# A decoder layer on eight cores: first three units' weights laid out by chunks of x, and a first transfer that holds x and weights together

**Profile.** One profiled execution on the slowest core, in us unless ns is written; L12 is line 12 of the kernel. 1 busy time (PEld: TensorE's weight loads), 2 busy tenths in 40 slices (PEclk: granted clock), 3 DMA queues, 4 the chain that ended last, 5 costly groups with the idle time before them and its releaser, 6 DMA issues.

```text
span 486.8 us, 6661 instructions; the slowest of 8 cores (480.0 to 486.8 us)
## 1 busy us (share of the span) xinstructions
PE 465.0 (96%) x2233; PEld 272.0 (56%) x2233; DVE 187.1 (38%) x220; ACT 181.1 (37%) x229; POOL 55.9 (11%) x73
## 2 busy tenths in 40 slices
PE   6799999999999999999999999999999999999764
PEld 5687565555655556555556587536888853333110
DVE  2994647576855624154117121861221012011202
ACT  4971257557576545035034111653233110001100
POOL 1484023132330320000000000000000000000000
PEclk9999999999999999999999999999999999999999
DMA  7999998998998999999999997999999879999993
GB/s 212 308 287 334 314 290 289 326 303 249 303 323 280 292 304 290 321 341 345 311 330 345 347 302 243 342 313 349 333 322 329 303 211 315 283 338 344 341 323 135
DMA packets 41952, 148.15 MB, mean 304 GB/s; under 512 B 4672, under 2 KB 6080, under 8 KB 41920
## 3 DMA queue, kind: packets, MB, share of 16 engines
q1 hardware_dynamic: 41056, 146.94, 93.3%
q10 hardware_dynamic: 864, 0.79, 0.6%
HBM read 147.19 MB, written 0.52 MB: 303 GB/s over the span
## 4 chain that ended last, share of the span: by engine, by line
PE 84%; SPq 7%; DMA 5%; ACT 1%; DVE 1%; issue 1%; DVEq 0%; ACTq 0%
PE bank L843 30%; PE bank L833 13%; PE bank L835 12%; PE bank L834 12%; SPq L736 7%; DMA ring_stages<-w_slabs 4%; PE bank L855 3%; PE bank L868 3%; PE bank L856 3%; PE bank L857 3%; DMA stage<-w_slabs 2%; PE bank L883 1%; PE bank L965 1%; PE bank L967 1%; PE bank L966 1%
## 5 line engine op out<-in xcount | busy, mean ns | idle before, releaser
L833 PE MATMUL bank<-act,w_hl 128*128 128x512 f32 x256 | 103.1, 403 | 4.6 <-DVE w_hl L1188 1.8
L835 PE MATMUL bank<-act,w_hl 128*128 128x512 f32 x256 | 99.9, 390 | 0.0
L834 PE MATMUL bank<-act,w_hl 128*128 128x512 f32 x256 | 99.8, 390 | 0.0
L843 PE MATMUL bank<-stage,x_own 128*64 128x512 f32 x368 | 85.1, 598 | 0.0
L833 PEld LDWEIGHTS bank<-act,w_hl 128*128 128x128 f32 x256 | 48.0, 188 | 32.8 <-issue 23.6
L835 PEld LDWEIGHTS bank<-act,w_hl 128*128 128x128 f32 x256 | 48.1, 188 | 10.4
L834 PEld LDWEIGHTS bank<-act,w_hl 128*128 128x128 f32 x256 | 48.1, 188 | 9.4 <-issue 0.2
L843 PEld LDWEIGHTS bank<-stage,x_own 128*64 128x64 f32 x368 | 24.6, 136 | 47.8 <-issue 47.8
L1173 DVE TENSOR_TENSOR w_hl<-stage,w_hl 128x1024 fp32r<-128x1024 f32 x25 | 31.1, 1248 | 38.9 <-ACT w_hl L1021 38.9
L1021 ACT CAST w_hl<-stage 128x1024 fp32r<-128x1024 f32 x25 | 26.0, 1042 | 41.9 <-PE bank L835 22.9
L1161 ACT ACTIVATE px<-bank,stage 128x512 f32<-128x512 f32 x16 | 11.0, 687 | 41.9 <-PE bank L857 41.9
(11 more groups left out here) (245 smaller groups left out, 563.5 us busy)
## 6 DMA issues: line engine op xcount, KB each, us to landing
stage<-w_slabs SPq DMA_DIRECT2D x153, 512.0 KB, 10.4
lru_stages<-w_slabs SPq DMA_DIRECT2D x33, 512.0 KB, 15.2
late_stages<-w_slabs SPq DMA_DIRECT2D x21, 512.0 KB, 18.5
ring_stages<-w_slabs SPq DMA_DIRECT2D x11, 512.0 KB, 16.3
probs_stages<-w_slabs SPq DMA_DIRECT2D x8, 512.0 KB, 14.7
tok_stage<-w_slabs SPq DMA_DIRECT2D x7, 512.0 KB, 9.9
stage<-xT SPq DMA_DIRECT2D x6, 512.0 KB, 13.7
heads_stage<-w_slabs SPq DMA_DIRECT2D x5, 512.0 KB, 14.6
```

The lines of the kernel that those rows point to most:

```text
L833: pe.matmul(dst, hi, act[:, k, 0, :], start=k == 0, stop=False)
L834: pe.matmul(dst, hi, act[:, k, 1, :], start=False, stop=False)
L835: mm = pe.matmul(dst, lo, act[:, k, 0, :], start=False, stop=k == KC - 1)
L843: mm = pe.matmul(dst[a * OWN:(a + 1) * OWN, :], own, slab[:, a * SEQ:(a + 1) * SEQ], start=k == 0, stop=last)
```

**Timings so far.**

| what | before |
|---|---|
| time, median of 3 runs | 487.44 us (486.86 to 488.52) |
| the profiled execution: time, span of its slowest core | 488.37 us, 486.8 us |
| PE busy | 465.0 us, 96% |
| DMA moved | 148.15 MB, mean 304 GB/s, 16 engines 93% busy |
| constant products (28 instructions) | 3.01 to 8.96 us |
| first transfer (x_head, 568 KB), issued, first use | 1.07, 7.16 us |
| last product of the streamed weights begins | 480.52 us |
| mean granted clock of TensorE, slowest core | 0.999 |

**Task.**

```python
h = rms_norm(x, norm_g)                       # x: 512 x 2048
proj = einsum('bsd,de->bse', h, w_in)         # w_in: 2048 x 12288, all of it float32
q, k, v, g_attn, xr, g_lru, m_attn, m_lru = split(proj)
ya = moba_attention(rms_norm(q), rms_norm(k), v) * silu(g_attn)
xr = causal_depthwise_conv(xr, conv_w, conv_b)
yb = rg_lru(xr, lru_wr, lru_br, lru_wi, lru_bi, lru_lambda) * silu(g_lru)
merged = sigmoid(m_attn) * (ya @ w_up_attn) + sigmoid(m_lru) * (yb @ w_up_lru)
x = x + merged @ w_out
pg = sigmoid(rms_norm(x, ple_norm_g) @ w_ple_gate + b_ple_gate)
out = x + (p @ w_ple) * pg
```

**Patch.** The weights of the first three units were six slabs, each half of one unit (eight chunks). They are now laid out chunk by chunk: block (k=0, unit 0), (0, 1), (0, 2), (1, 0), and so on, eight blocks in a slab. The first transfer held the columns of constants and chunks 0 and 1 of x, the second one slab of weights; now the first holds the constants, chunk 0 and four blocks, the second chunk 1 and four blocks. The products of these units follow the new layout. x and weight loads behind them are in another order, the squares of x come later on ScalarE, and WARM, the number of constant products, goes from 14 to 10 (each is two instructions).

```diff
@@ -74,7 +74,7 @@
 PE_LATE = {"rstd": 2.0, "gates": 2.5, "scores": 2.5, "probs_turn": 2.5, "q_turn": 1.5, "gl_turn": 1.5}
 SPLIT_US = 4.0
 STAGES = 12
-WARM = 14
+WARM = 10
 PIECES = {"unit": 4, "rows": PAIR, "group": 1, "v": 1}
 
 
@@ -111,11 +111,20 @@
 
 
 def make_loads(slabs):
-    loads = [("x", 0), slabs[0], ("x", 1), slabs[1], ("x", 2), slabs[2], ("x", 3), slabs[3], ("x", 4), ("x", 5), ("x", 6), slabs[4], ("x", 7), slabs[5]]
+    loads = [("x", 0), slabs[0], ("x", 1), slabs[1], ("x", 2), slabs[2], ("x", 3), ("x", 4), slabs[3], ("x", 5), slabs[4],
+             ("x", 6), slabs[5], ("x", 7)]
     return loads + slabs[6:]
 
 
-FIRST_PIECES = [(0, 0), (0, 1), (1, 0), (1, 1), (0, 2), (2, 0), (0, 3), (1, 2), (2, 1), (1, 3), (2, 2), (2, 3), (0, 4), (0, 5), (1, 4), (0, 6), (1, 5), (2, 4), (0, 7), (1, 6), (2, 5), (1, 7), (2, 6), (2, 7)]
+FIRST_BLOCKS = [(k, u) for k in range(KC) for u in range(FIRST)]
+
+
+def first_blocks(slab, j):
+
+
+    _, n, s = slab
+    at = (s * FIRST + n) * HALF + j * PAIR
+    return [(j * PAIR + i,) + FIRST_BLOCKS[at + i] for i in range(PAIR)]
 
 UNIT_SLABS = PAIR * len(UNITS)
 RING = [i % SPLITS for i in range(UNIT_SLABS)] + [(UNIT_SLABS + i) % 2 for i in range(XT_SLABS)]
@@ -148,12 +157,12 @@
         for i in range(XT_SLABS):
             step("act", "x_hi", i, 1.45 if i else 2.9, [("dma", "load", ("x", i))])
             step("dve", "x_lo", i, 1.66 if i else 3.0, [("act", "x_hi", i)])
-            step("act", "x_sq", i, 1.07, [("act", "x_hi", i)] + ([("dve", "x_add", max(i - 4, 1))] if i >= 4 else []), 5.0)
+            step("act", "x_sq", i, 1.07, [("act", "x_hi", i), ("act", "hi", splits[1 + i // 2]), ("act", "x_hi", min(i + 1, XT_SLABS - 1))] + ([("dve", "x_add", max(i - 4, 1))] if i >= 4 else []), 5.0)
             if i:
                 step("dve", "x_add", i, 1.27, [("act", "x_sq", i)] + ([("dve", "x_add", i - 1)] if i > 1 else [("act", "x_sq", 0)]),
                      6.0)
         step("dve", "x_own", 0, 1.25, [("dve", "x_lo", XT_SLABS - 1)], 4.0)
-        step("act", "lam", 0, 0.3, [("act", "x_hi", 0)], 8.0)
+        step("act", "lam", 0, 0.3, [("act", "hi", splits[2])], 8.0)
         step("pool", "lam", 0, 0.4, [("act", "lam", 0)])
         step("dve", "lam", 0, 0.4, [("pool", "lam", 0)], 8.0)
         step("pool", "softplus", 0, 9.0, [("dve", "lam", 0), gates_in], 5.0)
...
@@ -452,13 +462,15 @@
 W_OF = {slab: w for w, slab in enumerate(SLABS)}
 NW = len(SLABS)
 UNIT_END = {u: w for w, (kind, u, s) in enumerate(SLABS) if kind == "unit" and s == 1}
+UNIT_END.update({u: UNIT_END[FIRST - 1] for u in range(FIRST)})
 GROUP_END = {g: w for w, (kind, g, k) in enumerate(SLABS) if kind == "group" and k == CHUNKS[GROUPS[g][0]] - 1}
 ROWS_AT = {i: w for w, (kind, i, s) in enumerate(SLABS) if kind == "rows"}
 V_AT = {k: w for w, (kind, k, s) in enumerate(SLABS) if kind == "v"}
 LAST_UNIT = UNIT_END[len(UNITS) - 1]
 LAST_HALF = SLABS.index(("unit", len(UNITS) - 1, 0))
 
-W_ROW = {w: i for i, w in enumerate(w for w in range(NW) if SLABS[w][0] != "rows")}
+assert SLABS[0] == ("unit", 0, 0)
+W_ROW = {w: i for i, w in enumerate(w for w in range(1, NW) if SLABS[w][0] != "rows")}
 
 SPLIT_SLABS = [w for w in range(NW) if SLABS[w][0] in ("unit", "rows")]
 SPLIT_NO = {w: i for i, w in enumerate(SPLIT_SLABS)}
...
@@ -507,6 +519,7 @@
         ring_stages = sb("ring_stages", [P, 2 * SPLITS, SLAB])
         third_stages = ring_stages[:, 4:6, :]
         w_hi, w_lo = w_hl[:, :, 0, :], w_hl[:, :, 1, :]
+        first_x, first_w = stage[:, 0:2, 0:SEQ], stage[:, 0:2, SEQ:SLAB]
 
 
         with nc.sbuf_tensor("act", [P, KC, 2, SEQ], F32R) as act:
@@ -721,17 +734,23 @@
                         sy.wait_ge(slab_used, V_AT[KC - 1] + 1)
                 if BEFORE[i] is not None:
                     before, m = LOADS[BEFORE[i]]
-                    if before == "w":
+                    if BEFORE[i] < 2:
+                        wait_split(sy, 0)
+                        sy.wait_ge(x_split, 1)
+                        sy.wait_ge(x_squared, 1)
+                    elif before == "w":
                         wait_freed(sy, m)
                     else:
                         sy.wait_ge(x_split, m + 1)
                         sy.wait_ge(x_squared, m + 1)
                 if what == "x":
-                    src = xT[n - 1] if n else x_head
+                    src = xT[n - 1] if n else None
                 else:
-                    src = x_rows[SLABS[n][1]] if SLABS[n][0] == "rows" else w_slabs[W_ROW[n]]
+                    src = x_rows[SLABS[n][1]] if SLABS[n][0] == "rows" else w_slabs[W_ROW[n]] if n else None
                 if i == 0:
-                    sy.dma_start(head_stage[:, 0:HEAD + SLAB], x_head).then_inc(loaded[SLOT[i]], 16)
+                    sy.dma_start(head_stage[:, 0:HEAD + SLAB], x_head[:, 0:HEAD + SLAB]).then_inc(loaded[SLOT[i]], 16)
+                elif i == 1:
+                    sy.dma_start(stage[:, 1, :], x_head[:, HEAD + SLAB:]).then_inc(loaded[SLOT[i]], 16)
                 else:
                     sy.dma_start(slot(i), src).then_inc(loaded[SLOT[i]], 16)
                 if (what, n) == ("w", 2 * FIRST - 1):
@@ -825,15 +844,12 @@
 
         @block.tensor
         def _(pe):
-            def unit_chunks(dst, split, half, chunks):
-                for c in chunks:
-                    k = half * HALF + c
-                    hi = w_hi[:, split, c * P:(c + 1) * P]
-                    lo = w_lo[:, split, c * P:(c + 1) * P]
-                    pe.matmul(dst, hi, act[:, k, 0, :], start=k == 0, stop=False)
-                    pe.matmul(dst, hi, act[:, k, 1, :], start=False, stop=False)
-                    mm = pe.matmul(dst, lo, act[:, k, 0, :], start=False, stop=k == KC - 1)
-                return mm
+            def unit_chunk(dst, split, c, k):
+                hi = w_hi[:, split, c * P:(c + 1) * P]
+                lo = w_lo[:, split, c * P:(c + 1) * P]
+                pe.matmul(dst, hi, act[:, k, 0, :], start=k == 0, stop=False)
+                pe.matmul(dst, hi, act[:, k, 1, :], start=False, stop=False)
+                return pe.matmul(dst, lo, act[:, k, 0, :], start=False, stop=k == KC - 1)
 
             def group_slab(dst, slab, kind, k, last):
 
@@ -892,25 +908,23 @@
                     what, n, s = SLABS[w]
                     if w in SPLIT_NO:
                         split = RING[SPLIT_NO[w]]
-                        if w == 0 and j < PAIR:
+                        if w == 0 and j == 0:
                             pe.wait_ge(w_first_split, 1)
-                        elif w == 0 or j == 0:
+                        elif j == (PAIR if w == 0 else 0):
                             wait_split(pe, w)
                     else:
                         wait_loaded(pe, w)
                         slab = slot(LOAD_OF["w", w])
                     if what == "unit":
-                        if w == 0 and j == 0:
-                            pe.wait_ge(x_first, 1)
-                            unit_chunks(main[0][:, :], split, 0, [0])
-                            pe.wait_ge(x_split, 1)
-                            unit_chunks(main[0][:, :], split, 0, [1])
-                            continue
-                        if n < FIRST:
-                            pe.wait_ge(x_split, s * XT_SLABS // 2 + j + 1)
                         if s == 0 and j == 0 and n >= 3:
                             pe.wait_ge(unit_taken, n - 2)
-                        mm = unit_chunks(main[n % 3][:, :], split, s, range(PAIR * j, PAIR * (j + 1)))
+                        if n < FIRST:
+                            for c, k, u in first_blocks(SLABS[w], j):
+                                pe.wait_ge(x_split if k % PAIR else x_first, k // PAIR + 1)
+                                mm = unit_chunk(main[u][:, :], split, c, k)
+                        else:
+                            for c in range(PAIR * j, PAIR * (j + 1)):
+                                mm = unit_chunk(main[n % 3][:, :], split, c, s * HALF + c)
                         if j == PIECES["unit"] - 1:
                             mm.then_inc(slab_used, 1)
                     elif what == "rows":
@@ -1025,20 +1039,25 @@
                 n = LOAD_OF["x", i]
                 for c in range(PAIR):
                     k = i * PAIR + c
-                    sc.wait_ge(loaded[SLOT[n]], LOADED[n])
-                    sc.activation(act[:, k, 0, :], slot(n)[:, c * SEQ:(c + 1) * SEQ], ACT.Identity,
+                    if i == 0:
+                        sc.wait_ge(loaded[SLOT[c]], 16)
+                    else:
+                        sc.wait_ge(loaded[SLOT[n]], LOADED[n])
+                    src = first_x[:, c, :] if i == 0 else slot(n)[:, c * SEQ:(c + 1) * SEQ]
+                    sc.activation(act[:, k, 0, :], src, ACT.Identity,
                                   scale=cols[:, C_NORM + k:C_NORM + k + 1]).then_inc(x_hi_ready, 1)
-                    if k == 0:
-                        wait_loaded(sc, 0)
```

(50 more changed lines are left out.)

**Effect.** Run time stayed within half a per cent, down by 0.31%.

The changed kernel took 486.24 us (median of 12 runs, 484.37 to 488.86) beside 487.37 us of the kernel before: ratio 0.9969, interval 0.9956 to 0.9982. It is faster by 1.1 us by the medians and 1.5 us by the ratio (0.9 to 2.1 us by its interval), where 2.7 us was forecast.

A forecast was written before the change was run, and what follows sets the result against it. TensorE's waits for first operands were taken to bound the head, transfers the tail. 1.3 us plus 2.0 us gave 3.3 us at the head, 2.7 kept: 487.4 - 2.7 = 484.7 us, between 482.9 and 487.4.

The forecast's parts named there:

- First product 1.3 us sooner: At the head, x and weights in one transfer bring the first real product from 10.75 to about 9.4 to 9.5 us.
- Two later waits, 2.0 of 2.79 us closed: TensorE's gaps of 1.71 us before 14.07 and 1.08 before 16.77 mostly close; 2.0 us counted.
- Fewer constant products only lengthen an idle stretch: Before the first real product, TensorE's idle stretch grows from 1.8 to about 2.2 us, with no other effect.
- PE is unbroken behind 16.77 us, so the saved time moves everything: After its three head gaps PE is busy without a break for hundreds of microseconds, so saved time moves everything behind.
- 0.82 of the lead reaches the end: Of 3.3 us gained at the head, 2.7 us is kept at the transfer-bound tail; some is lost where transfers lack room.
- Both causes named for a slower kernel: Changed order of later work, or clock lost to longer idling, brings a later 3 to 4 us wait: 489.2 us; slower 0.11.
- the transfers set the pace all along: Weaker rival, whole kernel: the chip's transfers set the pace and time stays at 487 us; within 0.3% 0.21.

**Why the prediction came out as it did.**

The direction was right, and so was the path by which a head start of PE reaches the end. The size was not: it was forecast that PE would be 3.3 us ahead at the head and that 2.7 us of it (0.82) would reach the end. Measured was 1.1 us by the medians and 1.5 by the ratio. Positions of PE below are means of the eight cores in one execution of each kernel.

- **First product 1.3 us sooner.** It came 0.97 us sooner on average (9.62 to 8.65 us), 0.7 on the slowest core. Splitting x and weights from one transfer works: ScalarE's first rounding to the first product took 2.44 us on every core, 2.8 to 3.8 us in the kernel before. The shorter run of constant products was needed too. With 14 of them and the new layout the first product came at 9.17 us, since three of the cores whose first load landed early were held back by the constant products.
- **Two later waits, 2.0 of 2.79 us closed.** On the slowest core both are gone, and on average PE's idle time between the first product and 25 us fell from 2.49 to 0.49 us. By 36 us PE had done 112.9 products of the first units against 100.5, and 12.4 products at 0.228 us are a lead of 2.8 us. This already contains what the lower clock took: 4.5 slow products a core on average against 1.8, or about 0.6 us.
- **Fewer constant products only lengthen an idle stretch.** False for the clock: with 10 instead of 14, half of the cores ran 8 to 12 products at 1.2 GHz behind idle stretches of 2.10 to 2.57 us. With 14 put back in the changed kernel all cores kept 2.4 GHz and PE was 0.9 us further at 25 us; the time did not change by more than the noise (486.41 against 486.24 us).
- **PE is unbroken behind 16.77 us, so the saved time moves everything.** This is the step that failed. The unbroken row held for the old pace and the old order of loads. The new list puts x's last pair behind the sixth weight slab, and the four small loads (the mask, two of gate weights, p), issued right after that slab, now go ahead of x. The last pair was used at 33.7 instead of 27.0 us, and PE lost 0.93 us between 25 and 50 us where it had lost none. With these loads moved behind x that loss was zero and the kernel took 485.62 us. Nor was the rest free: with 14 constant products as well, PE gave 0.92 us back at 53 us, waiting behind the weights of the fourth unit, the first that is not laid out by chunks; they had not landed (on one core ScalarE stood 6.68 us for them), while the transfers run at a share of 0.99 from 9 to 50 us in every kernel. That the transfers cap the lead there is read from these figures; no run tested it.
- **0.82 of the lead reaches the end.** A line through the eight kernels measured (these two, and six with more or fewer constant products or the small loads moved) gives 0.85, with a standard error of 0.14. At the start of the last slab of v, near 390 us, the changed kernel's lead was 1.53 us, and 1.53 times 0.82 is 1.25 us, inside the measured 1.1 to 1.5. The 0.82 was a guess and not worked out from rows, so that it fits so well is partly luck.
- **Rivals.** Both causes named for a slower kernel showed in part: the clock fell, and a wait appeared later, but of 0.93 us and not of 3 to 4, so the gain was not overdrawn. That the transfers set the pace all along is refuted for the kernel as a whole, since the time follows PE's position; from 9 to 50 us they are at their limit.

The main cause of the measured outcome: PE's earlier start and its shorter waits before 25 us put it 1.53 us ahead at the last slab of v (391.73 to 390.20 us), and this lead is the gain. Holding PE back with 34 constant products, with everything else as changed, took the lead to 0.5 us and the time to 487.35 us, that of the kernel before. What made it 1.5 and not 3.3: at the head it was 2.8, since the lower clock took 0.6 us and the first product came 0.3 us less early than counted, while the closed waits were worth some 0.4 us more than the 2.0 us of idle time. Then the wait for the last pair of x took 0.93 us, shown by its going when the small loads were moved. The remaining 0.4 us went between 36 and 390 us. Some 0.2 of it belongs to that wait: a product is shown busy for 0.39 us where the next could start after 0.23, so each wait costs more than its idle time. With 34 constant products, where PE has no wait at all, the lead still falls by 0.2 us (0.66 to 0.5), and where that goes was not looked for.

**What to carry to other kernels.**

A row that shows an engine busy without a break says nothing of how close its inputs were: before you pass a head start on to the end, look at the transfers of the stretch behind it (here a share of 0.99 with ScalarE waiting on DMA) and count which one lands too late at the new pace. When a list of loads is reordered, follow everything that is issued at a fixed place in it. A delay put in on purpose, here more constant products, is a cheap way to price a head start: 2 us later cost no position at 390 us, 4 us later cost the gain.

**What the runs showed of the hardware.**

- Constant products (128 columns) and the clock: with 34 of them (68 instructions) they start 0.213 us apart at first and 0.112 us apart later, nearly twice the rate, while the granted clock column reads 1.00 from the span's start. The spacing of products is the better witness there. The step came at 9.0 us on core 1, shown here, and at 6.1 to 8.7 us on the other cores. With 10 of them (20 instructions) the last started by 7.2 us, and only core 0 had the step before it ended. The clock column can miss the lower level later too: core 2 of the changed kernel ran twelve products 0.43 us apart from 10.3 us on with the column at 1.00.

```profile
5.00:7.00 2.00, 2.00 (x12) 2.00 (x11) 0.00 (x0) 0.00 (x0) 0.00 (x0) 1.00 1.01 164
7.00:9.00 2.00, 2.00 (x11) 2.00 (x11) 0.83 (x3) 1.23 (x2) 0.00 (x0) 1.00 0.94 293
9.00:11.00 2.00, 2.00 (x20) 2.00 (x19) 0.86 (x2) 0.66 (x2) 0.00 (x0) 1.00 0.98 334
```

- The first transfer lands at different times on the cores of one execution: in the changed kernel ScalarE began with it at 4.94 to 5.20 us on cores 1, 3, 5 and 7 and at 6.94 to 7.64 us on cores 0, 2, 4 and 6, and the latter were the ones with slow products. In other executions the early and the late cores were others.
